# Delta rule: keys and values brought to token order by VectorE, SyncE and DRAM in place of TensorE

**Profiler page.** How to read it: one execution, slowest core, us unless ns; L and a number is a source line. 1 busy time by engine, 2 the same in 40 slices (tenths; PEclk the granted TensorE clock), 3 DMA queues, 4 the chain that set the end, 5 groups by cost and what they waited for, 6 DMA issues and landing times.

```text
span 1891.0 us, 26887 instructions
## 1 busy us (share of the span) xinstructions
PE 1880.6 (99%) x8912; PEld 1565.4 (83%) x8912; DVE 1202.9 (64%) x2246; ACT 819.7 (43%) x1581; POOL 112.1 (6%) x172
## 2 busy tenths in 40 slices
PE   9999999999999999999999999999999999999999
PEld 7788888888888888888888888888888888888887
DVE  6564687788777865734467575757575757576333
ACT  5653444444444544523354343434343435354111
POOL 0100011011111010001000000000000000000100
PEclk9999999999999999999999999999999999999999
DMA  8721233223232212344333334343434333333441
GB/s 322 289 105 68 81 96 80 83 82 78 78 85 81 78 67 100 115 153 144 136 125 109 134 126 141 120 138 123 135 125 135 126 132 127 132 122 131 147 153 67
DMA packets 56145, 230.25 MB, mean 122 GB/s; under 512 B 7072, under 2 KB 23072, under 8 KB 35616
## 3 DMA queue, kind: packets, MB, share of 16 engines
q1 hardware_dynamic: 46224, 194.01, 29.4%
q0 software_dynamic: 9728, 35.49, 6.8%
q10 hardware_dynamic: 144, 0.10, 0.0%
HBM read 207.13 MB, written 22.45 MB: 121 GB/s over the span
## 4 chain that ended last, share of the span: by engine, by line
PE 92%; DVE 3%; DMA 3%; ACT 1%; SPq 0%; issue 0%; DVEq 0%; ACTq 0%
PE gemm L1580 80%; PE pb L1580 12%; DMA raw<-in_w 2%; PE pb L1583 1%; DVE w_lo L891 1%; DVE act_lo L900 1%; DMA way_w<-scratch 0%; ACT w_hi L448 0%; DMA scratch<-way_w 0%; DVE scratch L1458 0%; SPq L263 0%; SPq L304 0%; DVE scratch L1101 0%; DVE scratch L1459 0%; DMA way_v<-scratch 0%
## 5 line engine op out<-in xcount | busy, mean ns | idle before, releaser
L1580 PE MATMUL gemm<-act_hi,w_hi 128*128 128x512 f32 x2304 | 919.8, 399 | 0.2 <-DVE act_lo L900 0.2
L1580 PE MATMUL gemm<-act_lo,w_hi 128*128 128x512 f32 x2320 | 904.1, 390 | 0.1
L1580 PE MATMUL gemm<-act_hi,w_lo 128*128 128x512 f32 x2304 | 900.3, 391 | 0.0
L1580 PEld LDWEIGHTS gemm<-act_hi,w_lo 128*128 128x128 f32 x2304 | 432.7, 188 | 92.6
L1580 PEld LDWEIGHTS gemm<-act_lo,w_hi 128*128 128x128 f32 x2320 | 436.9, 188 | 83.9 <-ACT w_hi L448 0.4
L1580 PEld LDWEIGHTS gemm<-act_hi,w_hi 128*128 128x128 f32 x2304 | 433.7, 188 | 82.4 <-issue 0.8
L448 ACT ACTIVATE w_hi<-raw 128x512 fp32r<-128x512 f32 x616 | 337.2, 619 | 379.5 <-PE gemm L1580 358.9
L891 DVE TENSOR_TENSOR w_lo<-raw,w_hi 128x512 fp32r<-128x512 f32 x624 | 399.2, 695 | 153.7 <-ACT w_hi L448 147.2
L1580 PEld LDWEIGHTS pb<-scratch 128*128 128x128 f32 x932 | 135.9, 192 | 26.7 <-DVE scratch L1262 5.8
L1580 PE MATMUL pb<-scratch 128*128 128x128 f32 (+3 forms) x932 | 141.6, 279 | 2.2 <-DVE scratch L906 1.7
L1435 DVE SCALAR_TENSOR_TENSOR scratch<-gemm,scratch 128x512 f32<-128x512 f32 x24 | 16.6, 692 | 93.2 <-PE gemm L1580 93.2
(11 more groups left out here) (299 smaller groups left out, 1658.3 us busy)
## 6 DMA issues: line engine op xcount, KB each, us to landing
raw<-in_w SPq DMA_DIRECT2D x154, 1024.0 KB, 4.8
way_w<-scratch SPq DMA_DIRECT2D x15, 640.0 KB, 5.1
scratch<-way_w SPq DMA_DIRECT2D x60, 160.0 KB, 3.1
scratch<-in_rows_in POOLq DMA_DIRECT2D x6, 1024.0 KB, 8.3
big<-in_xT POOLq DMA_DIRECT2D x4, 1024.0 KB, 9.1
scratch<-rows POOLq DMA_DIRECT2D x16, 256.0 KB, 6.1
scratch<-in_xT POOLq DMA_DIRECT2D x16, 256.0 KB, 3.0
x<-big POOLq DMA_DIRECT2D x16, 256.0 KB, 2.3
```

Of the source, the lines that this page charges most:

```text
L1580: return nc.tensor.matmul(out, a, b, start=start, stop=stop, skip_group_check=skip)
```

**Timings so far.**

- median of 3 runs: 1891.28 us (1890.98 to 1893.86)
- profiled execution: its own time: 1892.67 us
- profiled execution: span: 1891.0 us
- TensorE busy: 1880.6 us, 99%
- VectorE busy: 1202.9 us, 64%
- ScalarE busy: 819.7 us, 43%
- 230 to 725 us (7 heads and more): TensorE / VectorE / ScalarE busy of 495.00 us: 494.56 / 388.90 / 228.10 us
- the same stretch: granted TensorE clock, DMA share: 1.00, 0.27

**Computes.**

```python
q, k, v = silu(causal_conv(h @ w_q)), silu(causal_conv(h @ w_k)), silu(causal_conv(h @ w_v))
q, k = l2norm(q) * d**-0.5, l2norm(k)
vb, kb = v * beta[:, None], k * beta[:, None]
T = solve_triangular(I + strict_lower(kb @ k.T * decay), I)
value = T @ vb
k_cumdecay = T @ (kb * exp(g_cum)[:, None])
k_dec = k * exp(g_last - g_cum)[:, None]
for each chunk c:
    v_new = value[c] - k_cumdecay[c] @ state
    o[c]  = q_g[c] @ state + attn_intra[c] @ v_new
    state = state * exp(g_last[c]) + k_dec[c].T @ v_new
```

**Change tried.** After the keys of a head are scaled, and again after its values are, VectorE turns the 32x32 blocks of the 128x512 tile into `turn_t`; SyncE writes `turn_t` to DRAM and reads it back in four parts, regrouped, into `KVRAW` (the last slot of `big`). The two scalings read `KVRAW` instead of PSUM: values in the next head's q unit as before, keys at the start of the head's own v unit instead of in the next head's q unit. TensorE's transposes go; its wait for `mixed` moves ahead of the first chunk's output. The counts on the shared DRAM semaphore are moved up in the second layer.

```diff
             def regroup(dst, src, way, count, done):    # unchanged
                 sp.dma_start(way, src).then_inc(sem["turned"], 16)
                 sp.wait_ge(sem["turned"], 16 * count)
                 groups = way.rearrange("(a j) (q x) -> q j a x", a=NB, q=NB)
                 for q in range(NB):
                     sp.dma_start(dst[q * Q:(q + 1) * Q, :].rearrange("j (a x) -> j a x", a=NB), groups[q]).then_inc(sem[done], 16)

-            loads(4, U_D2 + 4)
+            loads(4, U_DN + 4)
+            for h in range(DN):
+                u = U_DN + 4 * h + 4
+                one_load(u)
+                one_load(u + 1)
+                sp.wait_ge(sem["dn_turn"], 2 * h + 1)
+                regroup(KVRAW, turn_t[:, :], way_v, 2 * h + 1, "dn_in")
+                one_load(u + 2)
+                one_load(u + 3)
+                sp.wait_ge(sem["dn_turn"], 2 * h + 2)
+                regroup(KVRAW, turn_t[:, :], way_v, 2 * h + 2, "dn_in")
+            loads(U_ZU + 4, U_D2 + 4)
...
# q_or_k
-                    [values_and_keys, keys_of_state][j](p)
+                    [values, keys_of_state][j](p)
...
                     .then_inc(sem["dn_n"], 1)
+                if j == 1:
+                    dve.wait_ge(sem["dn_n"], 3 * h + 2)
+                    V.transpose(by_row(turn_t[:, :], NB), KTT).then_inc(sem["dn_turn"], 1)
...
             def v_of_head(h, p=None):
+                dve.wait_ge(sem["dn_in"], 128 * h + 64)
+                V.tensor_tensor(in_order(KDEC, NB), by_row(KVRAW, NB), col(h, "ekd"), ALU.mult)
                 conv(h, 3, 2)
                 level(h, 1)
                 dn_lo(h, 3)
                 dve.wait_ge(sem["dn_sig"], 4 * h + 4)
                 V.tensor_tensor(pair(VT, 0), pair(Y, 0), pair(E, 0), ALU.mult)
                 V.tensor_tensor(pair(VT, 1), turned(Y), turned(E), ALU.mult).then_inc(sem["dn_n"], 1)
+                dve.wait_ge(sem["dn_n"], 3 * h + 3)
+                V.transpose(by_row(turn_t[:, :], NB), VT).then_inc(sem["dn_turn"], 1)
...
-            def values_and_keys(h):
-                dve.wait_ge(sem["tp"], 2 * h + 1)
-                V.tensor_tensor(v3(KDEC), v3(pb[5][:, :]), col(h, "ekd"), ALU.mult)
-                dve.wait_ge(sem["tp"], 2 * h + 2)
-                V.tensor_tensor(v3(VB), v3(pb[1][:, :]), col(h, "beta"), ALU.mult)
+            def values(h):
+                dve.wait_ge(sem["dn_in"], 128 * h + 128)
+                V.tensor_tensor(in_order(VB, NB), by_row(KVRAW, NB), col(h, "beta"), ALU.mult)
...
-            def transposes(h):
-                pe.wait_ge(sem["mixed"], h + XA)
-                for c in range(NB):
-                    ins = tp(pb[5][:, c * P:(c + 1) * P], blk(KTT, c))
-                ins.then_inc(sem["tp"], 1)
-                pe.wait_ge(sem["dn_n"], 3 * h + 3)
-                for c in range(NB):
-                    ins = tp(pb[1][:, c * P:(c + 1) * P], blk(VT, c))
-                ins.then_inc(sem["tp"], 1)
...
# beside
-                    if j == 1:
-                        part(1, 4, 6)
-                        transposes(p)
-                        part(1, 6, 9)
-                    else:
-                        part(2, 4, 9)
+                    part(j, 4, 9)
...
                 new_values(p, 0)
                 part(3, 0, 1)
+                pe.wait_ge(sem["mixed"], p + XA)
                 chunk_out(p, 0)
```

More of the change, by code:

```diff
@@ L105, in build @@
         sb("above_v", [P, 2 * S])
+        with ExitStack() as shared:
+            shared.enter_context(nc.sbuf_tensor("below_turn", [P, 4 * S], F32))
+            turn_t = shared.enter_context(nc.sbuf_tensor("turn_t", [P, S], F32))
         parts = sb("parts", [P, 5 * S], F32R)
@@ L135, in build @@
         KDEC = tl(11)
+        KVRAW = big[:, (DN - 1) * S:DN * S]
         VB, QG, XI, YI, UI = (tl(i) for i in range(4, 9))
@@ L244, in build @@
             dn_y dn_sig dn_s dn_sq dn_sl dn_ss dn_r dn_n
-            rows_t rows_out rows_in eg kb dec_in dec_e kk at ai tp kbg m_lvl y_ps yt u_ps u_sb w_ps xy
+            rows_t rows_out rows_in eg kb dec_in dec_e kk at ai dn_turn dn_in kbg m_lvl y_ps yt u_ps u_sb w_ps xy
             ks_ps vd vn_ps vn o_ps s_ps st o_sq o_sl o_ss o_r qg
@@ L311, in _ @@
                 sp.wait_ge(sem["v_turn"], 2 * h + 1)
-                regroup(VRAW, VTURN, way_v, 4 * h + 1, "va_in")
+                regroup(VRAW, VTURN, way_v, 2 * DN + 4 * h + 1, "va_in")
                 one_load(u + 2)
@@ L315, in _ @@
                 sp.wait_ge(sem["w_turn"], 2 * h + 1)
-                regroup(WB, SPB, way_w, 4 * h + 2, "aw_in")
+                regroup(WB, SPB, way_w, 2 * DN + 4 * h + 2, "aw_in")
                 one_load(u + 4)
@@ L319, in _ @@
                 sp.wait_ge(sem["v_turn"], 2 * h + 2)
-                regroup(VRAW, VTURN, way_v, 4 * h + 3, "vb_in")
+                regroup(VRAW, VTURN, way_v, 2 * DN + 4 * h + 3, "vb_in")
                 one_load(u + 6)
@@ L323, in _ @@
                     sp.wait_ge(sem["w_turn"], 2 * h + 2)
-                    regroup(WB, SPB, way_w, 4 * h + 4, "bp_in")
+                    regroup(WB, SPB, way_w, 2 * DN + 4 * h + 4, "bp_in")
                 one_load(u + 7)
@@ L1220, in col @@
             def col(h, name):
-                return gate_v[name][:, :, bass.ds(h, 1)].broadcast_to([P, NB, P])
-            def values_and_keys(h):
-                dve.wait_ge(sem["tp"], 2 * h + 1)
-                V.tensor_tensor(v3(KDEC), v3(pb[5][:, :]), col(h, "ekd"), ALU.mult)
-                dve.wait_ge(sem["tp"], 2 * h + 2)
-                V.tensor_tensor(v3(VB), v3(pb[1][:, :]), col(h, "beta"), ALU.mult)
+                return gate_v[name][:, :, bass.ds(h, 1)].rearrange("p c (q i) -> p c q i", q=1).broadcast_to([P, NB, NB, Q])
+            def values(h):
+                dve.wait_ge(sem["dn_in"], 128 * h + 128)
+                V.tensor_tensor(in_order(VB, NB), by_row(KVRAW, NB), col(h, "beta"), ALU.mult)
             def keys_of_state(h):
@@ L1312, in levels_3_4 @@
                 level(last, 4)
-                values_and_keys(last)
+                values(last)
             def levels_5_6():
```

**Predicted.** The prediction took TensorE to bound the delta rule, with VectorE close behind. Minus 7 us (transposes) plus 5 (recurrence) plus 9 (fourth level) made about 7 us slower: 1898 us, range 1888 to 1903.

**Effect.** Change in run time: +0.79%.

The changed kernel takes 1907.55 us in the median, where the kernel before takes 1892.2 us. The ratio is 1.0079 with a 95% interval of 1.0064 to 1.0094: some 14 us slower. Forecast were 1898 us with a range of 1888 to 1903.

What follows compares the result with a forecast made beforehand.

Steps and rivals of the forecast that it cites:

- VectorE arrives only just in time at several hand-overs: Delta rule: VectorE, busy 388.90 us, is close behind TensorE's 494.56 of 495.00 us and has little slack at several hand-overs.
- The turn of the keys delays the recurrence by 0.75 us: Just before the recurrence: VectorE's added turn costs TensorE about 0.75 us in 7 heads, 5.2 us.
- TensorE's 0.87 us are given back at the fourth level of the solve: Fourth level: some 1.3 us of VectorE work ahead gives back the 0.87 us; with 0.6 us more, some 9 us.
- The trip through DRAM ends no wait: Transfers through DRAM ahead of the scalings: they have most of a unit to land and should end no wait.
- The scalings keep their size: VectorE's scalings of keys and values keep their length; that of the keys moves forward by over two units of work.
- Without the transposes TensorE asks at the fourth level some 0.2 us before the result is there: Fourth level: VectorE's result stands at 340.6; TensorE asks at 341.26, and without the transposes at 340.4.
- the forecast's other side: VectorE's waits and loop gaps absorb its added work, so only TensorE's 7 us count: 1884.3 us; over 0.2% faster: 0.17.
- the forecast's terms: Losses per head: about 0.75 us at the recurrence, and 0.6 us at the fourth level beyond the 0.87 us given back.

**Why the prediction was right in direction and wrong in size.**

The main cause of the loss: the change takes 0.87 us a head off TensorE and puts VectorE's work on the places where TensorE waits for VectorE. With VectorE's work as before, but the keys and values still taken through DRAM, the kernel took 1888.1 us against 1892.2 before and 1906.6 after. So all of the 14 us, and 4 us more, are VectorE's. In the figures below, the period of a head is the time from the start of one head's recurrence to the next head's, 58.80 us before and 61.24 us after.

- "VectorE arrives only just in time at several hand-overs": right. TensorE waits now for VectorE's results in the solve and the recurrence, the places that the forecast named, for 14.5 us in the records, where it was 0.3 us before.
- "The turn of the keys delays the recurrence by 0.75 us": right. Without this turn the period falls by 0.71 us.
- "TensorE's 0.87 us are given back at the fourth level of the solve": right. With the eight transposes a head put back into the changed kernel, the period stayed at 61.25 us and the time rose by 1.6 us only, where 7 us had been saved on paper.
- "The trip through DRAM ends no wait": right. VectorE stood idle before neither scaling, and the run with all transfers but without the added VectorE work was the fastest.
- "The scalings keep their size": wrong, and this is the step that failed. It gave the scaling of the keys 0.65 us, from the row of the old one, which read PSUM. The new one reads both operands from SBUF while GpSimd computes a mask from SBUF, and took 1.52 us. With its source in PSUM again, at the same place and in the same order of reading, it took 0.65 us, the period fell to 60.39 us and the kernel took 1902.1 us, inside the range of 1888 to 1903. The scaling of the values went from 0.67 to 1.09 us in the same way. The profile before had shown the effect: one quarter of the weights' low part, 0.69 us in the median, took 1.09 us beside such a mask.
- "Without the transposes TensorE asks at the fourth level some 0.2 us before the result is there": too low. With VectorE unchanged the period fell by 0.39 us instead of 0.87, so 0.48 us a head came back at once. The total that could be won was 4 us, and not the 7 us of the forecast's other side (1884.3 us). The forecast let TensorE start when the result ends; in the changed kernel its matmul starts 0.14 us after that (341.81 against 341.38 + 0.29).
- Not foreseen: after a wait of 1.69 us TensorE once went on at 1.2 in place of 2.4 GHz. That head of the changed kernel's profile lost 1.5 us.

The profiled executions give the sum. They are 13.9 us apart (1891.0 and 1904.9 us), where 7 us were forecast. GpSimd's hold is 4.1 us of that and the fall of the clock 1.5 us. The 8.3 us that are left (1899.3 us with the keys' source in PSUM) are 1.3 us over the forecast: a steady head grew by 1.59 us there, and the forecast's terms give 0.75 plus 0.6 us.

The Trainium skill has the rule that the forecast lacked: the page "SBUF — State Buffer", section "Who interferes with whom", says that a VectorE instruction with two SBUF inputs contends with a GpSimd instruction that reads SBUF, and one with at most one SBUF input does not (outside the two-port modes). The trace agrees: 1.52 us with two, 0.65 us with one, beside the same mask of 0.75 us. The same page of the Trainium skill also says that the order of issue decides who blocks. By these records VectorE's scaling began 0.21 us ahead of the mask and was held all the same; GpSimd's spans are rough, so who asked first stays open.

**What to carry to other kernels.**

Where a busy engine waits for a second one at fixed hand-overs, work taken off the first gained here no more than the slack there, and work put on the second ahead of such a place counted in full (0.71 us for a turn of 0.71 us), although it was busy for only 64% of the span. Take the length of a moved instruction from a row with the same operands in the same memories and the same neighbours: beside GpSimd, an operand that moved from PSUM to SBUF more than doubled it here (0.65 to 1.52 us). The trip through DRAM ended no wait here; placing the scaling where GpSimd is at rest, or giving VectorE's part to an engine with slack, was not tried.

**What the runs showed of the hardware.**

VectorE was held for the whole rest of GpSimd's instruction rather than slowed: the scaling of the keys ended 0.56 us after the mask, that of the values 0.55 us (347.27 + 1.09 against 347.07 + 0.74), though the first began ahead of the mask and the second behind it. Where no mask held them they took 0.65 us (second pass of the changed kernel) and 0.68 us (with the keys' scaling put back ahead of that of the values).

TensorE's clock can fall after a short wait. In the changed kernel's fifth steady pass, after 1.69 us of waiting that ended at 586.35, the granted clock of the stretch around it was 0.61 (the third number from the end):

```profile
586.00:590.40 4.40, 4.05 (x13) 3.37 (x14) 4.38 (x8) 2.60 (x6) 0.73 (x1) 0.61 0.00 0
```

and matmuls started 0.43 us apart (1.2 GHz) instead of 0.23 (2.4 GHz). The five other passes with waits of 1.68 to 1.71 us kept the full clock; without the keys' turn three of six fell, after waits of 1.68 to 1.70 us. With the keys' scaling reading PSUM none of six fell, after five waits of 1.41 to 1.44 us and one of 1.68 us, and with waits of 0.8 us none did. What decides between them is open.

GpSimd's second load of rows came some 5 us late in the second pass of all seven kernels traced, the one before included (4.7 us). In the changed kernel this moved the mask away from the scaling of the keys in that pass. Why it is late is open.
